# First loads in another order: two weight tiles in halves, x in row tiles

**Profile.** The page is one execution under the profiler, slowest core; times in us unless marked ns, Lnnn a source line. Parts: engine busy times, 40 slices in busy tenths (PEclk is TensorE's granted clock), DMA queues, the critical chain, the costliest instruction groups (busy, mean ns, idle before and its releaser), DMA issues.

```text
span 1461.3 us, 17347 instructions
## 1 busy us (share of the span) xinstructions
PE 1397.0 (96%) x6524; PEld 1140.0 (78%) x6524; DVE 817.8 (56%) x907; ACT 682.1 (47%) x870; POOL 43.6 (3%) x99
## 2 busy tenths in 40 slices
PE   5999999999999999999999999999999869999997
PEld 4888878888888788888877788887787557788886
DVE  4455567665455645544577645557674274665553
ACT  5444454453434544343565634446642362454442
POOL 1000010010000100000001000001000000000000
PEclk9999999999999999999999999999999887999999
DMA  7655646546556445555642455564443311565540
GB/s 243 207 192 175 227 144 231 174 136 195 184 190 236 157 140 189 186 193 185 211 159 87 139 184 195 173 232 170 173 147 115 115 59 58 173 230 176 186 170 29
DMA packets 160157, 247.10 MB, mean 169 GB/s; under 512 B 9006, under 2 KB 104424, under 8 KB 160104
## 3 DMA queue, kind: packets, MB, share of 16 engines
q1 hardware_dynamic: 159824, 246.28, 50.6%
q10 hardware_dynamic: 280, 0.10, 0.0%
HBM read 245.30 MB, written 1.05 MB: 169 GB/s over the span
## 4 chain that ended last, share of the span: by engine, by line
PE 89%; DVE 5%; ACT 4%; issue 1%; POOL 0%; DMA 0%; ACTq 0%; POOLq 0%; DVEq 0%
PE GU L510 16%; PE GU L512 16%; PE GU L511 16%; PE DD L510 11%; PE DD L511 11%; PE DD L512 11%; PE TB L547 2%; PE TB L683 2%; DVE xl L1717 1%; ACT whi L1222 1%; PE DD L1083 1%; DVE wlo L1702 1%; ACT xh L1234 1%; ACT sm L1619 0%; ACT junk L1243 0%
## 5 line engine op out<-in xcount | busy, mean ns | idle before, releaser
L1702 DVE TENSOR_TENSOR wlo<-raw,whi 128x2048 fp32r<-128x2048 f32 (+1 forms) x226 | 512.8, 2281 | 249.4 <-ACT whi L1222 249.3
L1222 ACT ACTIVATE whi<-raw 128x2048 fp32r<-128x2048 f32 (+1 forms) x226 | 429.8, 1910 | 173.2 <-PE DD L512 168.3
L510 PE MATMUL GU<-whi,xh 128*128 128x512 f32 (+1 forms) x1088 | 433.2, 398 | 14.2 <-DVE xl L1717 8.9
L512 PE MATMUL GU<-whi,xl 128*128 128x512 f32 (+1 forms) x1088 | 425.2, 391 | 0.0
L511 PE MATMUL GU<-wlo,xh 128*128 128x512 f32 (+1 forms) x1088 | 424.4, 390 | 0.0
L510 PEld LDWEIGHTS GU<-whi,xh 128*128 128x128 f32 x1088 | 206.0, 189 | 62.6 <-issue 15.0
L512 PEld LDWEIGHTS GU<-whi,xl 128*128 128x128 f32 x1088 | 205.7, 189 | 43.7
L511 PEld LDWEIGHTS GU<-wlo,xh 128*128 128x128 f32 x1088 | 206.4, 190 | 40.0
L510 PE MATMUL DD<-whi,hth 128*128 128x512 f32 x496 | 194.8, 393 | 0.0
L512 PE MATMUL DD<-whi,htl 128*128 128x512 f32 x496 | 193.2, 390 | 0.0
L511 PE MATMUL DD<-wlo,hth 128*128 128x512 f32 x496 | 193.0, 389 | 0.0
(11 more groups left out here) (265 smaller groups left out, 910.3 us busy)
## 6 DMA issues: line engine op xcount, KB each, us to landing
raw<-in_w_ffn_gate SPq DMA_DIRECT2D x88, 512.0 KB, 4.0
raw<-in_w_ffn_up SPq DMA_DIRECT2D x88, 512.0 KB, 4.9
raw<-in_w_ffn_down SPq DMA_DIRECT2D x88, 512.0 KB, 4.3
raw<-in_w_ff SPq DMA_DIRECT2D x64, 512.0 KB, 4.4
raw<-in_w_in SPq DMA_DIRECT2D x40, 512.0 KB, 4.5
raw<-in_w_conv_in SPq DMA_DIRECT2D x24, 512.0 KB, 4.9
raw<-in_w_kv SPq DMA_DIRECT2D x16, 512.0 KB, 4.8
raw<-in_w_conv_out SPq DMA_DIRECT2D x8, 512.0 KB, 4.6
```

Of the source, the lines that this page charges most:

```text
L510: pe.matmul(dst, h, w_h, start=start, stop=False)
L512: return pe.matmul(dst, l, w_h, start=False, stop=stop)
L1222: nc.scalar.activation(whi[s][:, 0:size], raw[s][:, 0:size], ACT.Copy).then_inc(hi_done[s], 1)
L1702: nc.vector.tensor_tensor(wlo[s][:, 0:size], raw[s][:, 0:size], whi[s][:, 0:size].bitcast(F32), ALU.subtract).then_inc(lo_done[s], 1)
```

**Timings so far.**

| | before |
|---|---|
| median of 3 runs | 1460.23 us (1458.57 to 1460.5) |
| time of the profiled execution | 1463.02 us |
| span of the profiled execution | 1461.3 us |
| PE busy | 1397.0 us, 96% |
| PEld busy | 1140.0 us, 78% |
| DVE busy | 817.8 us, 56% |
| ACT busy | 682.1 us, 47% |
| POOL busy | 43.6 us, 3% |
| moved by DMA | 247.10 MB, mean 169 GB/s |

**Reference program.**

```python
D_MODEL = 1024
SEQ = 256
D_FF = 256 * ((8 * D_MODEL // 3 + 255) // 256)
...
def rms_norm(x, g):
    xf = x.astype(jnp.float32)
    y = xf * lax.rsqrt(jnp.mean(xf * xf, axis=-1, keepdims=True) + EPS)
    return (y * g.astype(jnp.float32)).astype(x.dtype)

def swiglu(h, w_gate, w_up, w_down):
    return (jax.nn.silu(h @ w_gate) * (h @ w_up)) @ w_down
...
def first_block(x, g_norm, w_ffn_gate, w_ffn_up, w_ffn_down, ...):
    for layer in range(DEPTH):
        g = g_norm[layer]
        f = swiglu(rms_norm(x, g[0]), w_ffn_gate[layer, 0], w_ffn_up[layer, 0], w_ffn_down[layer, 0])
        x = x + 0.5 * rms_norm(f, g[1])
        ...
```

**Modification.**

- x is loaded as two DMAs of 128 rows each instead of one, the first before all weights and the second behind weight tiles 0 and 1. Each half has its own semaphore.
- Weight tiles 0 and 1 are loaded in halves (256 of the 512 rows each), and ScalarE and VectorE split them by halves. TensorE starts on half of tile 0, and its first product (`first_head`) waits by halves.
- The row of gains of the 12 norms of the first block (`g_norm`) has a semaphore of its own. Only it is transposed into `col1` ahead of x. The other nine small loads go to `rows2`; four of them are issued by SP behind weight tiles 2 and 3, one by ScalarE behind its split of tile 1. TensorE waits for them in `first_head` after the first row tile's product, and transposes them there.
- The first bank of x of row tile 1 is transposed after tile 0's product for row tile 0, the second after tile 1's.
- The loads for later use (two gain rows broadcast to all partitions, lambdas, positions, two small weights) move behind weight tile 6; `dve_setup` moves behind the first FFN. ScalarE runs a small Copy on `ident` early.

```diff
-R_GKV, R_N1, R_N2, R_LB = 96, 104, 112, 120
-R_PEK, R_PEV, R_SUB, R_HG, N_SM2 = 24, 40, 56, 57, 58
+N_SM1 = 96
+R_PEK, R_PEV, R_SUB, R_HG = 24, 40, 56, 57
+R_GKV, R_N1, R_N2, R_LB, N_SM2 = 58, 66, 74, 82, 90
...
@@ -314,7 +316,7 @@
             return (STEPS2, 2) if name == "ff" else (STEPS, 1)
 
 
-        SMALL_LOADS = 10
+        SMALL_LOADS = 9
         small = sb("small", [P, 1056])
         mask3 = sb("mask3", [P, 3 * P])
         sm = sb("sm", [P, 2, 2, 3 * P])
@@ -458,27 +460,50 @@
                     sp.wait_ge(x_ready, 4 * (i - 1))
                 sp.dma_start(gain[:, i % 2, :], GAIN[i].broadcast_to([P, D])).then_inc(gain_loaded[i % 2], 16)
 
-            def ffn_loads(name, done=0):
+            def ffn_loads(name, done=0, then=None):
                 steps, nd = ffn_shape(name)
                 per = 2 + nd
                 load_next(4 + per - done)
+                if then:
+                    then()
                 with sp.Fori(0, steps - 3) as i:
                     for e in ent[at[0]:at[0] + per]:
                         load(e, i)
                 at[0] += per * (steps - 3)
                 load_next(2 * nd)
 
-            sp.dma_start(x[:, :, :], a["x"][0].rearrange("(t p) d -> p t d", p=P)).then_inc(x_loaded, 16)
-            load_next(4)
-            load_gain(0)
-            load_gain(1)
-            for i, name in enumerate(("lambda_q1", "lambda_k1", "lambda_q2", "lambda_k2")):
-                sp.dma_start(lamv[:, i, :], a[name].broadcast_to([P, 64])).then_inc(lam_loaded, 16)
-            with nc.allow_non_contiguous_dma(reason="256 positions"):
-                sp.dma_start(posi[:, :], a["positions_2"][0].rearrange("(t p) -> p t", p=P)).then_inc(mix_loaded, 16)
-            for t_, name in ((w2k, "cmp_w2_k_2"), (w2v, "cmp_w2_v_2")):
-                sp.dma_start(t_, a[name][0].rearrange("(h p) d -> p h d", p=P)).then_inc(mix_loaded, 16)
-            ffn_loads("ffn0", done=4)
+            def load_by_halves(e):
+
+                for half, done in ((0, half_loaded[at[0]]), (1, loaded[e.slot])):
+                    ks = slice(2 * half, 2 * half + 2)
+                    for _, cs, src in e.pieces:
+                        sp.dma_start(view(raw[e.slot], e)[:, ks, cs], src(0)[:, ks, :]).then_inc(done, 16)
+                at[0] += 1
+
+            def load_x(t):
+                sp.dma_start(x[:, t, :], a["x"][0, t * P:(t + 1) * P, :]).then_inc(x_loaded[t], 16)
+
+            def load_rest():
+
+                load_gain(0)
+                load_gain(1)
+                for i, name in enumerate(("lambda_q1", "lambda_k1", "lambda_q2", "lambda_k2")):
+                    sp.dma_start(lamv[:, i, :], a[name].broadcast_to([P, 64])).then_inc(lam_loaded, 16)
+                with nc.allow_non_contiguous_dma(reason="256 positions"):
+                    sp.dma_start(posi[:, :], a["positions_2"][0].rearrange("(t p) -> p t", p=P)).then_inc(mix_loaded, 16)
+                for t_, name in ((w2k, "cmp_w2_k_2"), (w2v, "cmp_w2_v_2")):
+                    sp.dma_start(t_, a[name][0].rearrange("(h p) d -> p h d", p=P)).then_inc(mix_loaded, 16)
+
+            load_x(0)
+            load_by_halves(ent[0])
+            load_by_halves(ent[1])
+            load_x(1)
+            load_next(2)
+            for row, src in ((R_PEK, a["cmp_pe_k_2"][0]), (R_PEV, a["cmp_pe_v_2"][0])):
+                sp.dma_start(rows2[row:row + 16, :], src.rearrange("(k j) d -> k (j d)", j=2)).then_inc(small_loaded, 16)
+            sp.dma_start(rows2[R_SUB:R_SUB + 1, :], a["g_subln"]).then_inc(small_loaded, 16)
+            sp.dma_start(rows2[R_HG:R_HG + 1, :], a["hgrn_norm_g_2"]).then_inc(small_loaded, 16)
+            ffn_loads("ffn0", done=4, then=load_rest)
             load_next(seg["ffn1"] - at[0])
             load_gain(2)
             ffn_loads("ffn1")
@@ -574,6 +599,32 @@
                     if n.d:
                         pe.wait_ge(d_used[t], n.d)
                 n.d += 1
+
+            def first_head():
+
+                e0, e1 = ent[n.next:n.next + 2]
+                n.next += 2
+                for t in range(TT):
+                    for half, e in enumerate((e0, e1)):
+                        pe.wait_ge(t_used[half], t + 1)
+                        if t == 0:
+                            pe.wait_ge(half_lo, half + 1)
+                            mm = x_rows(GU[:, t, :], e, half, t, range(2))
+                            pe.wait_ge(lo_done[e.slot], 1)
+                            mm = x_rows(GU[:, t, :], e, half, t, range(2, 4))
+                            if half == 0:
+                                pe.wait_ge(x_loaded[1], 16)
+                                x_bank(1, 0)
+                        else:
+                            mm = x_rows(GU[:, t, :], e, half, t)
+                            mm.then_inc(used[e.slot], 1)
+                    if t == 0:
+                        mm.then_inc(gu_ready, 1)
+                        x_bank(1, 1)
+                        pe.wait_ge(small_loaded, SMALL_LOADS * 16)
+                        pe.transpose(DD[:, 3, 0:N_SM2], rows2[:, :], ident[0:N_SM2, 0:N_SM2]).then_inc(cols_t, 1)
+                n.gu += 1
+                pe.wait_ge(cols_ready, 2)
 
             def head():
 
@@ -784,7 +835,10 @@
                             mm.then_inc(d_ready, 1)
                     n.t = [t0[0] + steps, t0[1] + steps]
 
-                head()
+                if name == "ffn0":
+                    first_head()
+                else:
+                    head()
                 t0 = list(n.t)
                 if name == "ff":
                     n.d += 1
@@ -1180,13 +1234,12 @@
                 full_to_dd(rest_of_merged, early=((0, 0), (1, 0)))
 
 
-            pe.wait_ge(small_loaded, SMALL_LOADS * 16)
             pe.wait_ge(const_ready, 1)
-            pe.transpose(TB[:, 0, 0:P], rows1[:, :], ident[:, :])
-            pe.transpose(TB[:, 0, P:P + N_SM2], rows2[:, :], ident[0:N_SM2, 0:N_SM2]).then_inc(cols_t, 1)
-            pe.wait_ge(x_loaded, 16)
-            pe.wait_ge(cols_ready, 2)
+            pe.wait_ge(norm_loaded, 16)
+            pe.transpose(TB[:, 1, 0:N_SM1], rows1[:, :], ident[0:N_SM1, 0:N_SM1]).then_inc(cols_t, 1)
+            pe.wait_ge(x_loaded[0], 16)
             x_bank(0, 0)
+            pe.wait_ge(cols_ready, 1)
             x_bank(0, 1)
             ffn("ffn0")
             pe_conv()
@@ -1642,25 +1695,43 @@
                                                    scale=cols(j))
                     ins.then_inc(xh_done, 1)
 
-            act.dma_start(rows1[0:96, :], a["g_norm"].rearrange("l j (k p) -> (l j k) p", p=P)).then_inc(small_loaded, 16)
+            def split_half(e, half):
+
+                s, hs = e.slot, slice(1024 * half, 1024 * half + 1024)
+                if half == 0:
+                    act.wait_ge(half_loaded[n.next], 32)
+                else:
+                    act.wait_ge(loaded[s], 32)
+                    n.next += 1
+                nc.scalar.activation(whi[s][:, hs], raw[s][:, hs], ACT.Copy).then_inc(hi_done[s] if half else half_hi, 1)
+
+            act.dma_start(rows1[:, :], a["g_norm"].rearrange("l j (k p) -> (l j k) p", p=P)).then_inc(norm_loaded, 16)
+            act.wait_ge(const_ready, 1)
+            nc.scalar.activation(junk[:, 0:P], ident[:, :], ACT.Copy)
             for row, src in ((R_GKV, a["g_kv"]), (R_N1, a["norm1_g_2"][0]), (R_N2, a["norm2_g_2"][0])):
-                act.dma_start(rows1[row:row + 8, :], src.rearrange("(k p) -> k p", p=P)).then_inc(small_loaded, 16)
-            act.dma_start(rows1[R_LB:P, :], a["lb_param_2"].rearrange("l (k p) -> (l k) p", p=P)).then_inc(small_loaded, 16)
+                act.dma_start(rows2[row:row + 8, :], src.rearrange("(k p) -> k p", p=P)).then_inc(small_loaded, 16)
+            act.dma_start(rows2[R_LB:N_SM2, :], a["lb_param_2"].rearrange("l (k p) -> (l k) p", p=P)).then_inc(small_loaded, 16)
+            act.wait_ge(cols_t, 1)
+            nc.scalar.activation(col1[:, :], TB[:, 1, 0:N_SM1], ACT.Copy).then_inc(cols_ready, 1)
+            act.wait_ge(cols_ready, 1)
+            prep_bank(PRE["pre0"], 0, 0)
+            split_half(ent[0], 0)
+            prep_bank(PRE["pre0"], 0, 1)
+            split_half(ent[0], 1)
+            split_half(ent[1], 0)
+            split_half(ent[1], 1)
             act.dma_start(rows2[0:R_PEK, :], a["w_conv"][0].rearrange("j (k p) -> (j k) p", p=P)).then_inc(small_loaded, 16)
-            for row, src in ((R_PEK, a["cmp_pe_k_2"][0]), (R_PEV, a["cmp_pe_v_2"][0])):
-                act.dma_start(rows2[row:row + 16, :], src.rearrange("(k j) d -> k (j d)", j=2)).then_inc(small_loaded, 16)
-            act.dma_start(rows2[R_SUB:R_SUB + 1, :], a["g_subln"]).then_inc(small_loaded, 16)
-            act.dma_start(rows2[R_HG:R_HG + 1, :], a["hgrn_norm_g_2"]).then_inc(small_loaded, 16)
-            act.wait_ge(cols_t, 1)
-            nc.scalar.activation(col1[:, :], TB[:, 0, 0:P], ACT.Copy).then_inc(cols_ready, 1)
```

(55 more changed lines are left out.)

**Outcome.** The edit hardly moved the run time (-0.33%).

| | before | after |
|---|---|---|
| median of 20 runs | 1460.45 us (1458.57 to 1464.52) | 1456.0 us (1453.37 to 1460.26) |
| ratio after / before, 95% interval | | 0.9967 [0.996, 0.9974] |
| time of the profiled execution | 1463.02 us | 1454.37 us |
| span of the profiled execution | 1461.3 us | 1452.6 us |
| PE busy | 1397.0 us | 1393.2 us |

The change makes the kernel 0.33% faster: 4.8 us by the ratio (1460.45 x 0.0033; 3.8 to 5.8 us by its interval), 4.45 us by the medians.

A forecast was written before the change was run, and what follows sets the result against it. TensorE, busy 96% of the span, bounds the kernel; a first matmul 7 us earlier, partly given back, brings the second group to 26.8 from 32.34 us, a 5.4 us gain: 1455.0 us, range 1452.8 to 1457.8 us.

The forecast's parts named there:

- Its mechanism: Kernel start: first product begins 7 us earlier, partly given back; TensorE's own matmuls carry the remaining 5.4 us to the end.
- What bounds the start: Kernel start: last of ten small loads at 9.65 us, whole-tile split, then 1.05 us of xl; first real matmul at 16.1 us.
- First matmul near 9.0 us: First product: needs gain row, half of x, quarter of two weight tiles; transposes, xh, xl, half split; 7 us earlier.
- Small loads near 18.5 us: First product, second row tile: waits for small loads queued behind 5 MB of x and weights; 5.2 MB at 350 GB/s.
- End of the first product near 24.7 us: Second row tile's 24 matmuls, after the small loads, end near 24.7 instead of 31.0 us.
- Next group at 26.8 us: Second group: ScalarE, after two whole splits, table load and gate, releases it at about 26.8 us, against 32.34 us before.
- Carried through: From the second column group on, only TensorE's own matmuls order the work, so microseconds saved earlier should reach the end.
- The sum: Whole kernel: 5.4 us gained by the second group, moved loads and setup having slack, gives 1455.0 us.
- its path to the other side: First group: small loads much later than 18.5 us, steps staying 0.43 us; all given back, 1461.5 us; slower: chance 0.03.

**Why the prediction was right, and the step that it missed.**

The prediction was 1455.0 us; 1456.0 us was measured, against 1460.45 us before. Its mechanism held, and so did its times up to the second group of columns. Behind that point it left out a loss of 1.58 us.

**What bounds the start.** It said that the first real matmul waited for ten small loads and then for the split of a whole weight tile. Right, and both are needed. With the small loads alone put back in front of x's transposes, the first product started at 14.62 us instead of 9.44 us and the kernel took 1462.43 us, no better than before. With the halves alone undone, it started at 12.68 us and the kernel took 1459.36 us. So the main cause of the gain is that the small loads left the front of the chain, with the split by halves second: without the first the change is worth nothing, without the second about one microsecond (1.1 us by the medians, 0.89 us in the trace, from 3.2 us faster to 2.0 us slower by the interval). The two do not add up, as whichever is late holds back the same first product.

What made the small loads late was mostly their number. ScalarE issued ten of them one after another, from 0.79 to 5.39 us, and TensorE waited for the last. From the chain of waits of before (ACTq is ScalarE's issuing):

```profile
0.79 0.46 ACTq L1645
...
4.79 0.29 ACTq L1652
```

The last, of 0.5 KB, was issued at 5.11 us and landed at 9.65 us, 4.54 us later. In the changed kernel the gain row of 48 KB, issued first at 0.80 us, landed 3.6 us after its issue. So 4.3 us of the delay are the turn in the row of issues, and about 1 us is the longer way to landing. The Trainium skill, "DMA: Bandwidth & Descriptors", section "Issuing engines are not separate DMA queues", says that DMAs of all issuing engines run on the same 16 DMA engines and interleave. The trace fits: with a queue of its own on ScalarE, the 0.5 KB still took 4.54 us while x and weights were moving. No run moves it without them, so what they cost it is not shown.

**The times on the way.** First matmul near 9.0 us: it was 9.44 us. Small loads near 18.5 us: 18.49 us, with 0.65 us of waiting. This hit is partly luck, since the terms given for it (5.2 MB at 350 GB/s, from 2.5 us on) make 17.4 us, and in two kernels with the same order of loads the same transpose came at 18.84 and 19.57 us. End of the first product near 24.7 us: 24.3 us. Next group at 26.8 us: 26.41 us, a gain of 5.93 us there, where the forecast had 5.4.

**Carried through.** It said that microseconds saved at the start would reach the end, since after the start TensorE's own matmuls order the work. Right: the changed kernel was 4.34 us ahead of the old one at 198 us, 4.47 us at 1002 us and 4.45 us in the medians. The later loads for other stages and the moved setup of VectorE cost nothing that the traces show.

**The step that failed.** The sum took the work behind the gate at its old price, 5.55 us from the start of the second group to the hidden transposes. It took 7.13 us (the hidden transposes are TensorE's first transposes of the hidden rows; the gate is ScalarE's first reading of the finished product, which releases this group). The change lengthened TensorE's idle time in front of this group from 1.20 to 2.09 us. ScalarE takes 7.32 us from its last copies of x to the gate, where it took 6.06 us before: two whole splits and a table load stand there in both kernels, and the sum of squares of the second row tile (1.07 us) and the copy of the other gains (0.25 us) are new there. After that idle time the granted clock fell to 0.52, the level of 1.2 GHz, for 3.4 us, and eight steps took 0.40 to 0.43 us instead of 0.23 us. This term, 1.58 us, was left out of the sum. The prediction had such a loss only as its path to the other side, far larger and by another road (late small loads). That the total still came within 1.0 us is in part luck: the second group came 0.5 us earlier than forecast and hid a third of the missing term.

That the idle time is the cause was tested from both sides. With 14 transposes that nobody reads in its place the stretch from the group's start to the hidden transposes took 5.55 us again. With one extra copy on ScalarE in the old kernel, which made the idle time there 2.16 us, it took 7.14 us. With ScalarE's gate put ahead of one of its splits and the sum of squares ahead of both, TensorE did not stop, the clock stayed up, and the transposes came 2.86 us earlier than in the changed kernel. In all, the drop followed in four kernels, with 2.09, 2.16, 2.83 and 2.99 us of idle time in front of the group, and in none of the three with 1.20 us, 0.57 us or none. Shorter gaps elsewhere were not followed by it either: 1.74 us at 19.57 us in the kernel with the gate moved, 1.43 us at 781 us and 1.67 us at 1029 us in the changed kernel. Each of these is one profiled execution, so how reliably it follows a gap of one length stays open. The Trainium skill, "TensorE: Matmul & The Clock Gate", section "HAM oscillation — how this bites in real kernels", describes matmul bursts that start slow again after a wait for a DMA. The trace agrees that a burst runs slow after a wait, here one for ScalarE and VectorE; but the first two steps of this burst, 0.47 and 0.26 us, were about as short as in the kernel before (0.47 and 0.24 us), and the slow ones began only with the third, at 27.13 us.

So the gain has this sum: 5.93 us at the second group, less 1.58 us for the clock, makes 4.35 us, which is the lead that the traces show from there to 1002 us. The medians show 4.45 us at the end; their interval, 3.8 to 5.8 us, is too wide to confirm it to a tenth.

**What to carry to other kernels.**

At a kernel's start, follow the first real matmul back and take from its chain every load that it does not read, however small: here ten small loads took 4.6 us to issue one after another, and the last, of half a kilobyte, landed 4.54 us after its issue. Then follow the new start one group further, since work that used to be hidden behind the late start (here two splits, a sum of squares, a table load and the gate, all on ScalarE) turns into idle time of the bottleneck engine. Price that idle time twice, once for its length and once for the slow steps that may come after it (here 0.89 us and 1.58 us), and look at the granted clock of the stretch behind each new gap.

**What the runs showed of the hardware that was not expected.**

- The granted clock in the records reads 1.00 from 9.00 to 13.40 us of the changed kernel, while the matmul steps there last 0.43 us, as they do at the recorded 0.52. The kernel before reads 1.00 from 16.10 to 20.50 us too, with steps of 0.43 us. In the first microseconds of both kernels the length of a step shows the clock and the recorded level does not.

```profile
9.00:13.40 4.40, 3.96 (x10) 3.18 (x11) 4.40 (x8) 2.81 (x3) 0.00 (x0) 1.00 1.08 366
```

- Useless work on the bottleneck engine can pay: 1.69 us of transposes that nobody reads, put where TensorE had been idle for 2.09 us, brought the end of the first FFN 1.26 us forward in the trace.
- The price of the drop was nearly the same each time: 7.13, 7.18, 7.13 and 7.14 us for a stretch that takes 5.55 us without it, although the idle time in front of it was 2.09, 2.99, 2.83 and 2.16 us.
